# Products of ones into an unread bank where TensorE rests

### What is the reference?

```python
# layer 0, recurrent mixer
h = rg_lru(xc, h0, w_a, b_a, w_i, b_i, lam)     # the recurrence (a scan over time)
y = (h * gate) @ w_out
# layer 1, conformer mixer
c = causal_depthwise(z_ext, dw_w, dw_b)         # 31 taps
c = silu(layernorm(c, ln_g, ln_b))
y = c @ w_pw2 + b_pw2
# both layers
x = x + y
x = x + peer(rmsnorm(x, norm_ffn), w_q, sub_keys, u_tab, v_tab)
```

### What does the change do?

A helper multiplies the tile of ones by a float32 operand into PSUM bank 7, which nobody reads at those moments. It is called in four places, all in TensorE's program. `cols` is the tile of constants, `T` is 288, `ones` has 128 columns.

```diff
+REST_FIRST, REST_LRU, REST_SUM, REST_LN = 30, 32, 24, 20
...
+        IDLE_BANK = 7
...
+            def keep_busy(count, moving):
+
+                for _ in range(count):
+                    nc.tensor.matmul(ps[:, IDLE_BANK, 0:moving.shape[1]], ones[:, :], moving,
+                                     start=True, stop=True)
+
...
                 if L == 1:
                     for c in range(CH):
+                        if c == CH - 2:
+                            keep_busy(REST_SUM, cols[:, 0:T])
                         pe.wait_ge(centred, c + 1)
...
                 sums = SUM_FFN[L]
+                if L == 0:
+                    pe.wait_ge(block_read, 2 * CH)
+                    keep_busy(REST_LRU, cols[:, 0:T])
+                else:
+                    keep_busy(REST_LN, cols[:, 0:T])
                 first_out(L)
...
             pe.wait_ge(consts_ready, 1)
+            keep_busy(REST_FIRST, ones[:, :])
+            pe.wait_ge(loaded, 16)
             layer(0)
```

### Where does the old version spend its time?

The page is one execution under the profiler, slowest core; times in us unless marked ns, Lnnn a source line. Parts: engine busy times, 40 slices in busy tenths (PEclk is TensorE's granted clock), DMA queues, the critical chain, the costliest instruction groups (busy, mean ns, idle before and its releaser), DMA issues.

```text
span 2238.6 us, 47256 instructions
## 1 busy us (share of the span) xinstructions
PE 2166.7 (97%) x19952; PEld 2130.2 (95%) x19952; DVE 1714.2 (77%) x3341; ACT 1017.5 (45%) x1485; POOL 84.8 (4%) x46
## 2 busy tenths in 40 slices
PE   7899999999999999999997899999999999999998
PEld 6799999999999999999996899999999999999998
DVE  6887986667877688866798679966668777788765
ACT  5653553334443444455664444533344433444453
POOL 1023000000000000000100050000000000000000
PEclk9999999999999999999998999999999999999999
DMA  5343544444444444445321644444444444444443
GB/s 169 113 144 123 173 154 146 142 142 155 153 155 143 146 148 143 142 161 205 123 83 40 136 130 151 165 148 144 149 147 155 151 143 150 142 144 147 154 163 114
DMA packets 99234, 320.99 MB, mean 143 GB/s; under 512 B 21328, under 2 KB 22480, under 8 KB 98768
## 3 DMA queue, kind: packets, MB, share of 16 engines
q1 hardware_dynamic: 89088, 314.69, 41.1%
q10 hardware_dynamic: 9936, 3.29, 0.9%
HBM read 315.50 MB, written 2.43 MB: 142 GB/s over the span
## 4 chain that ended last, share of the span: by engine, by line
PE 82%; DVE 9%; DMA 3%; ACT 3%; issue 1%; POOL 1%; SPq 0%; ACTq 0%; DVEq 0%
PE ps L761 26%; PE ps L763 25%; PE ps L762 25%; PE ps L821 6%; DMA land<-stream_dram 3%; DVE w_lo L1293 2%; DVE work L1184 1%; ACT w_hi L492 1%; POOL w_lo L441 1%; DVE hidden L1184 1%; DVE rstd L1005 0%; DVE work L1192 0%; DVE hidden L1204 0%; DVE act_lo L1010 0%; PE ps L746 0%
## 5 line engine op out<-in xcount | busy, mean ns | idle before, releaser
L761 PE MATMUL ps<-act_hi,w_hi 128*128 128x288 f32 x2688 | 814.5, 303 | 41.2 <-DVE act_lo L1010 17.2
L1293 DVE TENSOR_TENSOR w_lo<-land,w_hi 128x1024 fp32r<-128x1024 f32 x560 | 684.7, 1223 | 169.5 <-ACT w_hi L492 164.1
L762 PE MATMUL ps<-act_hi,w_lo 128*128 128x288 f32 x2688 | 798.6, 297 | 0.0
L763 PE MATMUL ps<-act_lo,w_hi 128*128 128x288 f32 x2688 | 796.0, 296 | 0.0
L492 ACT CAST w_hi<-land 128x1024 fp32r<-128x1024 f32 x592 | 617.6, 1043 | 184.1 <-DMA land<-stream_dram 163.1
L761 PE MATMUL ps<-g_hi,w_hi 128*128 128x288 f32 x2048 | 610.1, 298 | 0.5 <-DVE x L1443 0.5
L762 PE MATMUL ps<-g_hi,w_lo 128*128 128x288 f32 x2048 | 603.6, 295 | 0.0
L763 PE MATMUL ps<-g_lo,w_hi 128*128 128x288 f32 x2048 | 603.5, 295 | 0.0
L761 PEld LDWEIGHTS ps<-act_hi,w_hi 128*128 128x128 f32 x2688 | 509.2, 189 | 47.6 <-issue 33.7
L763 PEld LDWEIGHTS ps<-act_lo,w_hi 128*128 128x128 f32 x2688 | 511.3, 190 | 0.0
L762 PEld LDWEIGHTS ps<-act_hi,w_lo 128*128 128x128 f32 x2688 | 510.2, 190 | 0.9
(11 more groups left out here) (172 smaller groups left out, 976.4 us busy)
## 6 DMA issues: line engine op xcount, KB each, us to landing
land<-stream_dram SPq DMA_DIRECT2D x592, 512.0 KB, 3.2
x<-x_dram SPq DMA_DIRECT2D x2, 576.0 KB, 7.4
y_t_dram<-hidden SPq DMA_DIRECT2D x8, 144.0 KB, 1.9
work<-keys_dram SPq DMA_DIRECT2D x1, 1024.0 KB, 7.3
work<-keys_dram ACTq DMA_DIRECT2D x1, 1024.0 KB, 5.4
work<-cstate_dram ACTq DMA_DIRECT2D x1, 960.0 KB, 8.1
cfs_t_dram<-hidden ACTq DMA_DIRECT2D x8, 120.0 KB, 6.7
work<-blocks_dram SPq DMA_DIRECT2D x4, 128.0 KB, 4.7
```

The source lines that it names most:

```text
L761: nc.tensor.matmul(out, w_hi[:, slot, wsl], hi, start=start, stop=False)
L762: nc.tensor.matmul(out, w_lo[:, slot, wsl], hi, start=False, stop=False)
L763: return nc.tensor.matmul(out, w_hi[:, slot, wsl], lo, start=False, stop=stop)
L1293: V.tensor_tensor(w_lo[:, k, :], land[:, n % LANDS, :], w_hi[:, k, :].bitcast(F32), ALU.subtract).then_inc(lo_by_dve, 1)
```

### How fast was the old version?

| | |
|---|---|
| time, median of 3 runs | 2241.6 us (2240.78 to 2243.09) |
| the profiled execution | 2240.52 us |
| its span | 2238.6 us |
| TensorE busy | 2166.7 us (97%) |
| VectorE busy | 1714.2 us (77%) |
| ScalarE busy | 1017.5 us (45%) |
| share of TensorE in the chain that ended last | 82% |
| idle of TensorE before `first_out`, layer 0 and layer 1 | 9.54 us and 6.33 us |
| idle of TensorE before the last chunks of the conformer's sums | 7.44 us |
| first product of TensorE | at 11.60 us |
| granted clock of TensorE, 90 to 100 us | 0.60 |
| granted clock of TensorE, 1210 to 1220 us | 0.67 |

### What happened to the run time?

Change in run time: +0.27%.

The changed kernel took 2248.75 us (median of 16 runs, 2246.01 to 2251.59) against 2241.98 us for the kernel before in the same comparison (16 runs, 2238.44 to 2247.1): ratio 1.0027, 95% interval 1.0019 to 1.0034. That is 6.8 us more, with 4.3 to 7.6 us by the interval. The profiled execution took 2248.71 us, its span is 2246.9 us.

The account below looks back on a forecast made before the run. The prediction took TensorE, busy 97% of the span, to bound the kernel. Its terms, +3.4 at the recurrence, +4.2 at the conformer and -0.8 at the beginning, sum to +6.8 us: 2248.4 us, range 2243.5 to 2252.

Parts of the forecast that it names:

- The cost of a call: In every burst: a plain float32 ones call takes two passes, about 0.49 us at the high clock.
- The recurrence: +3.4 us: Recurrence tail: 32 calls take 15.6 us against a rest of 9.54 us, ending 6 us late; net +3.4 us.
- The conformer: +4.2 us: Conformer tail: 24 calls fill 11.7 us where 7.44 were idle, then 20 take 9.7 us; net +4.2 us.
- The beginning: -0.8 us: Beginning: if 30 calls end before 11.6 us and the high clock lasts, some 18 products gain; 0.8 us counted.
- The other side: All bursts: calls cost half, bursts fit their rests, the low clock's loss comes back: 2237 us; chance of faster 0.1.

### Why was the prediction right?

The forecast was 2248.4 us, 6.8 us slower; measured were 2248.75 us and 6.8 us. The main cause of the outcome: the unread products are longer than the rests they fill, and TensorE's useful products, which stand behind them in its program, wait until the last has run. 32 calls at the recurrence's tail took 15.68 us in a rest of 9.54, and the outputs behind them came 3.12 us later; 24 and 20 calls at the conformer took 11.80 and 9.86 us in rests of 7.44 and 6.33, and the outputs came 3.30 us later. With the burst at the recurrence alone the kernel took 2250.88 us and with the two at the conformer alone 2252.19 us, against 2247.61 us for the kernel before (0.12% and 0.16% slower); with 64 calls at the recurrence in place of 32 its outputs came another 15.52 us later; with all three bursts halved, so that they fit, the slowdown was gone (ratio 0.9999, 0.9987 to 1.0010).

- *The cost of a call, 0.49 us at the high clock, from the first column sum.* Right: 15.52 us for 32 more calls is 0.485 us each. Plain float32 shows two records for a call, which the forecast called two passes, and one call takes as long as 3.6 of the kernel's own products at 0.133 us. The Trainium skill, "FP8 and Floating Point Precision", section "TensorE Precision Notes", gives true FP32 four passes through the array; the trace shows two records of 0.24 us for a call and not how many passes a record holds.
- *The recurrence: +3.4 us, and nothing won from the clock there, since the operands of the second half came only at 100.07 us.* Right: +3.12 us. With 16 calls in place of 32 the first half of the products ran at 0.13 us and TensorE then stood 2.37 us for those operands; the stretch, 21.00 us, was only 0.46 us shorter than before and 0.1 us shorter than the shortest of the kernels with no burst there.
- *The conformer: +4.2 us.* The mechanism was right, the size 0.9 us too large: 3.30 us. The step that was off compared two different places: after the change, the end of all 72 products of the first three outputs; before it, 1231.2 us, which was the end of the first output's last product, six products of 0.133 us (0.8 us) ahead of the 72nd.
- *The beginning: -0.8 us, from some 18 products at the high clock.* Not shown. The burst ended at 10.04 us, ahead of the operands; the products ran at 0.13 us, and the first column sum began 2.46 us earlier (17.57 against 20.03). VectorE took the reciprocal of that sum only 1.02 us earlier (23.53 against 24.55), because its own program, constants and a weight remainder, ran until then. 1.05 us was left ahead of the recurrence's tail, which is within the spread: of eight kernels profiled, the four without this burst came there at 82.2 to 83.1 us, the four with it at 81.8 to 82.6. Alone, the burst at the beginning changed nothing that can be measured (ratio 0.9998, 0.9988 to 1.0009).
- *The other side, 2237 us if a call cost half and each burst fitted.* Bursts of 16, 12 and 10 calls, which fit their rests, made this case. The conformer's stretch did win 3.28 us, as the forecast said (about 3), but the time at the end did not move (2247.22 against 2247.61 us), and with the conformer's 12 and 10 calls alone it did not either (2246.45 against 2245.97 us). So a fitting burst is not shown to be worth anything here, and where its 3.3 us go is not settled.
- The sum hit the median more closely than its terms deserve, and that is luck. The terms measured are +3.12 and +3.30 at the tails, 6.4 us, and 5.4 us with the -1.05 of the beginning, which is not clear of the spread; the forecast's excess of 0.9 us at the conformer and its 0.8 us for the beginning nearly cancel. The median difference of 6.8 has 4.3 to 7.6 us as its interval.

### What carries over to other kernels?

Before filling an engine's rest with unread work, cost that work by a call of the same type and shape in the trace and multiply: here every call past the rest delayed the next useful product by its whole length, 0.485 us. Then ask what the higher clock would bring: behind the recurrence the operands came too late for it to matter. A gain read from one stretch has to be looked for in the time as well; the 3.3 us that the two kernels with fitting bursts both won at the conformer were not there at the end.

### What was not expected of the hardware?

The views are of windows: busy us and instructions of each engine, then the granted clock, the DMA share and GB/s. First the kernel before, then the one with all three tail bursts halved, then the one with the burst at the beginning alone:

```profile
11.60:16.00 4.40, 4.40 (x18) 4.40 (x19) 4.40 (x14) 2.38 (x7) 0.00 (x0) 1.00 1.13 268
...
32.00:36.50 4.50, 3.74 (x13) 3.29 (x14) 4.43 (x12) 2.42 (x4) 0.00 (x0) 0.62 0.50 189
...
92.70:98.00 5.30, 5.30 (x22) 5.30 (x23) 5.19 (x9) 0.00 (x0) 0.00 (x0) 0.51 0.12 41
```

```profile
91.00:96.00 5.00, 4.80 (x36) 4.80 (x36) 4.91 (x10) 0.15 (x1) 0.00 (x0) 1.00 0.18 67
98.50:103.00 4.50, 4.44 (x33) 4.45 (x34) 2.62 (x8) 1.17 (x3) 0.00 (x0) 1.00 0.23 51
```

```profile
32.00:36.50 4.50, 4.30 (x29) 4.12 (x30) 4.43 (x11) 1.86 (x4) 0.00 (x0) 1.00 0.47 143
```

Behind the recurrence's rest of 9.54 us the kernel before ran at 0.51, with products at 0.24 us (1.2 GHz). In the halved kernel a rest of 2.37 us behind the recurrence's first half left the clock at 1.00 (2.4 GHz), while near the beginning of the kernel before a rest of 2.12 us, ahead of 32.76 us, was followed by a stretch at 0.62, with products at 0.24 us until 36.4. The changed kernel rested 2.13 us at the same place of its program, ahead of 31.73 us, and its products stepped 0.24 us until 36 us. With the burst at the beginning alone, the same place came after the same rest of 2.12 us, ahead of 32.20 us, and its products stepped 0.13 us, with the clock at 1.00. The length of the rest alone does not tell which of the two follows.

In the first 4.4 us of products in the kernel before, from 11.60 us on, the granted clock is written as 1.00 although 18 products took them, 0.24 us each: the step of the products is the surer sign.
